# Decoder block: the recurrent state of the preceding tokens built last to first in PSUM, with the conditioning on VectorE beside it

**Trace summary.** The page is one execution under the profiler, slowest core; times in us unless marked ns, Lnnn a source line. Parts: engine busy times, 40 slices in busy tenths (PEclk is TensorE's granted clock), DMA queues, the critical chain, the costliest instruction groups (busy, mean ns, idle before and its releaser), DMA issues. The chain is left out here.

```text
span 4184.1 us, 60498 instructions; the slowest of 8 cores (4149.9 to 4184.1 us)
## 1 busy us (share of the span) xinstructions
PE 3058.2 (73%) x18818; PEld 1664.5 (40%) x18818; DVE 1948.8 (47%) x6146; ACT 1137.0 (27%) x2185; POOL 354.8 (8%) x740
## 2 busy tenths in 40 slices
PE   7666666554554544475028999999999999999996
PEld 6544444332332332332014444444444444444442
DVE  1022222122222122248898777787777875355012
ACT  0133333222222222221023323142331423234120
POOL 0011000111110000010011000011001110001000
PEclk9566667666676776777558999999999999999998
DMA  8699210499960000063013555566555655555554
GB/s 278 150 139 138 58 48 34 52 124 124 128 93 26 13 26 26 13 155 129 21 41 107 144 157 144 162 174 177 148 145 159 171 166 139 154 158 167 152 153 123
DMA packets 222414, 493.10 MB, mean 118 GB/s; under 512 B 43651, under 2 KB 44564, under 8 KB 214806
## 3 DMA queue, kind: packets, MB, share of 16 engines
q1 hardware_dynamic: 199062, 380.15, 30.9%
q0 software_dynamic: 23040, 109.08, 17.7%
HBM read 522.16 MB, written 105.38 MB: 150 GB/s over the span
## 5 line engine op out<-in xcount | busy, mean ns | idle before, releaser
L1212 PE MATMUL ps<-d_h2tt,d_ut 128*128 128x512 bf16 x4096 | 973.7, 381 | 4.7 <-ACT d_gl L1310 3.8
L1225 PE MATMUL ps<-d_vt,d_g 128*128 128x512 bf16 x4096 | 968.6, 380 | 6.8 <-DMA d_vt<-Vbs 6.8
L1212 PEld LDWEIGHTS ps<-d_h2tt,d_ut 128*128 128x128 bf16 x4096 | 400.9, 98 | 489.2 <-issue 13.1
L1310 ACT ACTIVATE d_gl<-ps 128x512 bf16<-128x512 f32 x512 | 305.8, 597 | 924.6 <-PE ps L1212 920.0
L1225 PEld LDWEIGHTS ps<-d_vt,d_g 128*128 128x128 bf16 x4096 | 371.3, 98 | 391.1 <-issue 12.7
L1391 DVE TENSOR_TENSOR d_g<-d_gl,d_g 128x512 bf16<-128x512 bf16 x512 | 219.5, 429 | 483.8 <-ACT d_gl L1310 475.9
L1347 DVE TENSOR_TENSOR d_ohB<-iotab,d_rep 128x2048 bf16<-128x2048 bf16 x256 | 316.3, 1235 | 0.0
L1266 ACT CAST d_g<-ps 128x512 bf16<-128x512 f32 x512 | 294.2, 581 | 53.3 <-PE ps L1194 53.3
L1194 PEld LDWEIGHTS ps<-d_ohA,d_ohB 128*128 128x128 bf16 x4096 | 193.4, 102 | 180.3 <-issue 81.6
L1194 PE MATMUL ps<-d_ohA,d_ohB 128*128 128x64 bf16 x4096 | 210.9, 199 | 68.4 <-DVE d_ohA L1349 66.6
L1346 DVE TENSOR_TENSOR d_ohA<-iotab,d_rep 128x1024 bf16<-128x1024 bf16 x256 | 176.1, 688 | 22.5 <-POOL d_rep L1429 22.1
(11 more groups left out here) (212 smaller groups left out, 3544.2 us busy)
## 6 DMA issues: line engine op xcount, KB each, us to landing
d_ut<-UTs SPq DMA_DIRECT2D x512, 256.0 KB, 2.7
d_vt<-Vbs SPq DMA_DIRECT2D x512, 256.0 KB, 2.9
UTs<-put POOLq DMA_DIRECT2D x128, 256.0 KB, 17.6
Vbs<-pv POOLq DMA_DIRECT2D x128, 256.0 KB, 19.8
m_stage<-ada_w SPq DMA_DIRECT2D x12, 2048.0 KB, 10.3
f_xt<-x_pre SPq DMA_DIRECT2D x24, 1024.0 KB, 6.9
scs<-r_ssb SPq DMA_DIRECT2D x16, 1024.0 KB, 5.2
sq<-scs POOLq DMA_DIRECT2D x128, 128.0 KB, 3.3
```

The costliest lines, as they stand in the source:

```text
L1212: mm = e.matmul(bk(sbank(u, i)), lhsT=uv[:, c8, :], rhs=h2v[:, c8, :], start=(c8 == 0), stop=(c8 == 7))
L1225: mm = e.matmul(bk(b0 + j), lhsT=act[:, i, j * 128:(j + 1) * 128], rhs=vv[:, i % 2, :], start=(i == 0), stop=(i == HB - 1))
L1310: e.activation(out=gl[i % 2][:], in_=bk(sbank(u, i)), func=AF.Gelu).then_inc(a_gelu, 1)
```

**Timings so far.**

- time, median of 3 runs: 4180.32 us (4176.44 to 4489.38)
- the profiled execution's own time: 4185.6 us
- its span, slowest core: 4184.1 us (the cores: 4149.9 to 4184.1)
- TensorE busy, of the span: 3058.2 us (73%)
- VectorE: 1948.8 us (47%)
- ScalarE: 1137.0 us (27%)
- mean granted clock of that core: 0.821

**Task.**

```python
mod = silu(c) @ ada_w + ada_b
shift1, scale1, gate1, shift2, scale2, gate2 = split(mod, 6)
h = rmsnorm(x, norm1_g) * (1 + scale1) + shift1
q, k, v, g, p, a_lr = split(h @ w_in, IN_SPLITS)         # 256, 256, 512, 512, 512, 16 columns
log_a = log_sigmoid(a_lr @ gla_gate_w + gla_gate_b) / 16
o = gla(q, k, v, log_a)           # 4 heads; state = state * decay + k_t (x) v_t over all preceding tokens
o = rmsnorm(o, gla_norm_g) * silu(g)
x = x + gate1 * (concat(o, causal_pool(p)) @ w_out)
h = rmsnorm(x, norm2_g) * (1 + scale2) + shift2
x = x + gate2 * peer(h)           # 8 heads, product keys, top 16 of 16384 experts
out = rmsnorm(x, final_g)
```

**Modification.** The preceding tiles are taken one at a time, last to first. Since the sum runs backwards, what a token's key is scaled by is the decay of all tokens behind it, kept as a running sum in one PSUM bank (`cumulate`, `complete`), and no state is rescaled. The values are not projected per tile: with v = h @ Wv, the kernel sums key (x) normalized token (256 x 1024, four PSUM banks, `outer`) and the keys alone (`key_sum`) over all 48 tiles, applies gain and shift once to the sums, and multiplies by Wv once at the end. The gain is folded into the key weights, the shift into a bias row, and the gate's two small matrices are multiplied into one of 256 columns beside the keys, so one projection of 512 columns gives keys and gate. The conditioning is done on VectorE from transposed weights (`column`, one of 48 columns from one 512 KB load): 16 ahead of the tiles, 32 among them. The weights are cast to bf16 by GpSimd's DMAs; 8 pairs of expert tables are converted in this stage and 120 beside the own tokens. Semaphores now live to the end of the kernel. The host passes the transposed conditioning weights, c repeated over the partitions, and the transposed gate columns.

```diff
--- before.py
+++ after.py
...
-    c_col = din("c_col", [128, 8])
-    ada_w = din("ada_w", [D, 6 * D])
+    c_rep = din("c_rep", [128, D])
+    adaT = din("adaT", [48, 128, D])
...
-        def phase_mod():
...
         def phase_prefix():
...
+            NX, NXN, NA = 4, 6, 4
...
+            def ada_slot(j):
+                return (j - 16) * 3 // 2 if j >= 16 else -1
...
+                    def load_ada(j):
+                        if j >= NA:
+                            e.wait_ge(v_ad, j - NA + 1)
+                        e.dma_start(out=adt[j % NA][:], in_=adaT[j]).then_inc(s_ad[j % NA], 16)
+                    def load_x(n):
+                        if n >= NX:
+                            e.wait_ge(v_xn, n - NX + 1)
+                        t = NPRE - 1 - n
+                        e.dma_start(out=xt[n % NX][:], in_=x_pre[t * 128:(t + 1) * 128, :]).then_inc(s_x[n % NX], 16)
+                    e.dma_start(out=crep[:], in_=c_rep).then_inc(s_c, 16)
+                    for j in range(NA):
+                        load_ada(j)
+                    e.dma_start(out=waTs[:], in_=waT).then_inc(s_wk, 16)
+                    e.dma_start(out=gw[:], in_=gw17).then_inc(s_wk, 16)
+                    e.dma_start(out=gbr[:], in_=gw17[16:17, :]).then_inc(s_wk, 16)
+                    e.dma_start(out=wkzf3[:, :, 0:256], in_=wiv[:, :, 256:512]).then_inc(s_wk, 16)
+                    for j in range(NA, 8):
+                        load_ada(j)
+                    for dst, src in ((cs, cst), (cs2, cst2), (gngr, gng_rep), (pscs, pscT), (n1s, n1g), (n2s, n2g), (abT, ada_bT)):
+                        e.dma_start(out=dst[:], in_=src).then_inc(s_const, 16)
+                    for j in range(8, 16):
+                        load_ada(j)
+                    for n in range(NX):
+                        load_x(n)
+                    j = 16
+                    for n in range(NPRE):
+                        while j < 48 and ada_slot(j) <= n:
+                            load_ada(j)
+                            j += 1
+                        if n + NX < NPRE:
+                            load_x(n + NX)
...
+                @block.gpsimd
+                def _(e):
+                    e.wait_ge(v_pre, GAIN)
+                    for c in range(8):
+                        e.dma_start(out=winb[:, c, :], in_=wiv[:, c, :]).then_inc(s_win, 16)
+                    e.wait_ge(p_S, 20)
+                    for c in range(8):
+                        e.dma_start(out=woutb[:, c, :], in_=wov[:, c, :]).then_inc(s_wout, 16)
+                    e.dma_start(out=pwb[:].rearrange("p (g d) -> p g d", g=4), in_=pool_w.rearrange("g c d -> c g d")).then_inc(s_wout, 16)
+                    e.wait_ge(p_S, 32)
+                    convert(e, 0, 8)
...
+                    def turn(n):
+                        e.wait_ge(v_xn, n + 1)
+                        if n:
+                            e.wait_ge(a_ev, n)
+                            e.wait_ge(v_ev, n)
+                        for c in range(8):
+                            tr = e.transpose(out=bkb(7)[:, c * 128:(c + 1) * 128], in_=xn[n % NXN][:, c * 128:(c + 1) * 128], identity=identb[:])
+                        tr.then_inc(p_T, 1)
+                    def project(n):
+                        e.wait_ge(a_ev, n + 1)
+                        e.wait_ge(v_ev, n + 1)
+                        if n >= 2:
+                            e.wait_ge(v_kst, n - 1)
+                        b = bk(4 + n % 2)
+                        for c in range(8):
+                            e.matmul(b, lhsT=xT[n % 2][:, c * 128:(c + 1) * 128], rhs=wkz3[:, c, :], start=(c == 0), stop=False)
+                        e.matmul(b, lhsT=avgb[:], rhs=shiftb[:], start=False, stop=True).then_inc(p_kz, 1)
+                    def key_sum(n):
+                        e.wait_ge(v_kst, n + 1)
+                        e.matmul(bk(6)[:, 256:512], lhsT=onesb[:], rhs=kst[n % 2][:], start=False, stop=True, skip_group_check=True).then_inc(p_ks, 1)
+                    def outer(n):
+                        for hf in range(2):
+                            for dh in range(2):
+                                mm = e.matmul(bk(hf * 2 + dh), lhsT=kst[n % 2][:, hf * 128:(hf + 1) * 128], rhs=xn[n % NXN][:, dh * 512:(dh + 1) * 512],
+                                              start=(n == 0), stop=(n == NPRE - 1), skip_group_check=True)
+                        mm.then_inc(p_S, 1)
+                    def cumulate(n):
+                        e.wait_ge(a_sp, n + 1)
+                        e.matmul(bk(6)[:, 0:256], lhsT=cs[:, C_LATER:C_LATER + 128], rhs=spt[n % 2][:], start=False, stop=True, skip_group_check=True).then_inc(p_cum, 1)
+                    def complete(n):
+                        e.wait_ge(a_er, n + 1)
+                        e.matmul(bk(6)[:, 0:256], lhsT=cs[:, C_CAUS:C_CAUS + 128], rhs=spt[n % 2][:], start=False, stop=True, skip_group_check=True)
+                    e.wait_ge(s_wk, 64)
+                    for c in range(8):
+                        mm = e.matmul(bk(4 + c // 2)[:, (c % 2) * 256:(c % 2 + 1) * 256], lhsT=waTs[:, c * 128:(c + 1) * 128], rhs=gw[0:16, :], start=True, stop=True)
+                    mm.then_inc(p_wz, 1)
+                    e.wait_ge(v_pre, SHIFTS)
+                    for c in range(8):
+                        e.matmul(bk(0), lhsT=shrep[:, c * 128:(c + 1) * 128], rhs=wkzf3[:, c, :], start=(c == 0), stop=False)
+                    e.matmul(bk(0)[:, 256:512], lhsT=cs[0:1, C_ONES:C_ONES + 128], rhs=gbr[:], start=False, stop=True).then_inc(p_shift, 1)
+                    e.wait_ge(v_pre, SET)
+                    turn(0)
+                    turn(1)
+                    e.wait_ge(v_pre, WEIGHTS)
+                    e.wait_ge(v_pre, LOW)
+                    project(0)
+                    for n in range(NPRE + 1):
+                        if n + 2 < NPRE:
+                            turn(n + 2)
+                        if n + 1 < NPRE:
+                            project(n + 1)
+                        if n:
+                            key_sum(n - 1)
+                        if n < NPRE:
+                            cumulate(n)
+                        if n:
+                            outer(n - 1)
+                        if n + 1 < NPRE:
+                            complete(n)
+                    e.wait_ge(s_win, 16 * 8)
+                    e.wait_ge(v_pre, LAST)
+                    for c in range(8):
+                        mm = e.matmul(bk(7), lhsT=hl[:, c * 128:(c + 1) * 128], rhs=winb[:, c, 1536:2048], start=(c == 0), stop=(c == 7))
+                    mm.then_inc(p_pl, 1)
+                    e.wait_ge(a_S, 2)
+                    e.wait_ge(v_S, 2)
+                    for c in range(8):
+                        for hf in range(2):
+                            tr = e.transpose(out=bk((4, 5, 0, 1)[c // 2])[:, (c % 2) * 256 + hf * 128:(c % 2) * 256 + (hf + 1) * 128],
+                                             in_=Sf[hf][:, c * 128:(c + 1) * 128], identity=ident)
+                        if c % 2:
+                            tr.then_inc(p_ST, 1)
+                    for k in range(16):
+                        e.wait_ge(v_dg, k + 1)
+                        if k >= 8:
+                            e.wait_ge(v_gt, 1 + (k % 8) // 4)
+                        e.matmul(bk(2 + (k % 8) // 4)[:, (k % 4) * 128:(k % 4 + 1) * 128], lhsT=cs[:, C_ONES:C_ONES + 128], rhs=dg[k % 2][:], start=True, stop=True).then_inc(p_gt, 1)
+                    e.wait_ge(v_ST, 8)
+                    for h in range(4):
+                        for c in range(8):
+                            mm = e.matmul(bk(6)[0:64, h * 128:(h + 1) * 128], lhsT=ST3[:, c, h * 64:(h + 1) * 64], rhs=winb[:, c, 512 + h * 128:512 + (h + 1) * 128],
+                                          start=(c == 0), stop=(c == 7))
+                    mm.then_inc(p_st, 1)
...
+                    def norm(n):
+                        q = n % 4
+                        e.wait_ge(s_x[n % NX], 16 * (n // NX + 1))
+                        if n >= 4:
+                            e.wait_ge(v_xn, n - 3)
+                        if n:
+                            e.wait_ge(a_nm, 3 * n)
+                        e.activation(out=junk[:], in_=xt[n % NX][:], func=AF.Square, accum_out=ssq[:, q:q + 1]).then_inc(a_nm, 1)
+                        e.wait_ge(a_nm, 3 * n + 1)
+                        e.activation(out=ssq[:, 4 + q:5 + q], in_=ssq[:, q:q + 1], func=AF.Ln, scale=1.0 / D, bias=epsc[:, 0:1]).then_inc(a_nm, 1)
+                        e.wait_ge(a_nm, 3 * n + 2)
+                        e.activation(out=ssq[:, 8 + q:9 + q], in_=ssq[:, 4 + q:5 + q], func=AF.Exp, scale=-0.5).then_inc(a_nm, 1)
+                    def evac(n):
+                        e.wait_ge(p_T, n + 1)
+                        if n == 2:
+                            e.wait_ge(v_pre, LAST)
+                        if n >= 2:
+                            e.wait_ge(p_kz, n - 1)
```

(246 more changed lines are left out.)

152 lines of the change are left out of this document (26 added, 126 removed).

**Effect.** Change in run time: -10.2%.

The kernel takes 3754.94 us against 4178.38 (medians of 4 runs each). The ratio is 0.898, 95% interval 0.894 to 0.902, about 427 us less; it leaves out one run of each kernel (4489.38 and 3873.34 us), in the latter of which one die had a lower granted clock (0.827 to 0.835). The profiled execution took 3739.19 us, its slowest core 3737.5 us.

What follows compares the result with a forecast made beforehand. Stages run in sequence, so the time ahead of the own tokens counts fully: start 75, 48 tiles at 6.3 us (302) and finish 32 put their start near 409, 383 us earlier, giving 3797 us, range 3740 to 3875.

Steps and rivals of the forecast that it cites:

- That what is saved ahead of the own tokens is saved at the end: Whole kernel: stages run one behind another, so own tokens starting 383 us earlier shorten the end equally, unless later work slows.
- The sum: Time ahead of the own tokens: start about 75, tile loop 302 and finish 32 us, so own tokens start near 409.
- A pace of 6.3 us a tile, 302 us for the loop: Loop over 48 preceding tiles: most of it at the higher clock with a denser TensorE stream, 6.3 us each, 302 in all.
- 4.5 us of TensorE time at full clock: TensorE per preceding tile: transposes, projection, outer products, float32 matmuls and key sum take 4.5 us, 8.2 at the low clock.
- ScalarE, forecast at 4 us a tile: ScalarE per preceding tile: a square, its read, two small steps, a copy and three exponentials take about 4 us.
- 3.5 was forecast: VectorE per preceding tile: about 3.5 us of work.
- The start of 75 us: Ahead of the tile loop: 16 columns of conditioning from 8.4 MB, then the float32 shift row, take about 75 us.
- The finish of 32 us: Between the tile loop and the own tokens: the finish takes 32 us.
- Weight casts and conversions sharing the queues: Preceding tiles: loads take 3.1 us a tile, but weight casts and eight conversions share the queues early and late.
- The 36 conversions moved beside the own tokens: Own-token stage: the 36 conversions moved behind the own tokens' start cost nothing; TensorE's matmul rate hardly depends on DMA load.
- The rival, each tile's steps in series at 12.6 us and 4100 us in all: Tile loop: PSUM waits put steps in series, 12.6 us a tile, 4100 in all, no gain; within two per cent 0.02.
- The rival of a low clock throughout, or full queues, at 8 us a tile: Tile loop: low clock throughout or full DMA queues give 8 us a tile and about 3880 us; no separate chance given.

**Why the prediction was right.**

The forecast was 3797 us, range 3740 to 3875, faster with 0.97; the measured median is 3754.94, and the profiled execution, 3739.19, lies just below the range.

**The main cause.** The tiles of the preceding tokens now overlap. With the kernel's instructions kept and the steps of each tile merely put in series, the own tokens started at 577 us instead of 337, and the kernel took 3994.19 us in its profiled execution instead of 3739.19: 241 of the 444 us gained ahead of the own tokens are order, with the clock that comes with it. TensorE's idle time in the loop went from 230 us to 34, and the granted clock from 0.66 to 0.94. In the new form sums lie in PSUM, and only the running decay links one tile to the next. That this form was needed for the overlap is not shown: no run overlapped the tiles with the old arithmetic, and in the old loop only 3.4 of TensorE's 230 idle us ended with the state update. The other 203 us net are the conditioning taken out of its own stage (the tiles' first projection starts at 60 us where the stage alone ended at 176), against a finish of 30 us that did not exist, and some 118 us by which the loop is shorter even with its steps in series. This last term is only a remainder: 203 = 116 - 30 + 118 (rounded). By the traces it is about half idle time (230 us before, 170 with the new steps in series) and half busy time (373 and 311). Of the old idle time 135 us ended with the next pair's normalized tokens from ScalarE; with the new steps in series, where ScalarE's squares run three tiles ahead and VectorE does the scaling, TensorE waits for transposed tokens (77 us), gate (58) and decay (32) instead. Which change (squares ahead, gate detour, value copies, state update) gives how much was not run.

**That what is saved ahead of the own tokens is saved at the end: right.** The stages run one behind the other. On the slowest core of each kernel the own tokens start 453 us earlier and the kernel ends 447 us earlier; own tokens took 994 and 993 us to the first load of routing, routing 364 and 366, the dense stage 2034 and 2040.

**The sum: its terms were 70 us too long, the median only 42.** Forecast were 75 + 302 + 32 = 409 us ahead of the own tokens, and it took 60 + 249 + 30 = 339. The profiled execution came out 58 us below the forecast. The median came out nearer by a chance of the cores: in the two executions that set it (3751.82 and 3758.05 us) cores 4 and 5 ended at 3742 to 3756 us with a mean clock of 0.850 to 0.852, and the other six at 3710 to 3737 with 0.858 to 0.861.

**A pace of 6.3 us a tile, 302 us for the loop: the mis-sized term.** It measured 249 us, 5.2 a tile. The parts were nearly right: 4.5 us of TensorE time at full clock was forecast, an undisturbed tile takes 4.32, and one with four more matmuls 5.09. Too much was added for the low clock and for full queues. From 100 to 150 us ScalarE, forecast at 4 us a tile, is busy for 34.6 of 50 us, 3.0 a tile, and hides behind TensorE; VectorE's 27.5 of 50 is 2.4 a tile, where 3.5 was forecast. The Trainium skill, TensorE: Matmul & The Clock Gate, Part 1, says that the clock is throttled by default and that activity releases it. The traces agree: 0.66 with TensorE busy for 373 of 603 us, 0.94 with 215 of 249.

**The start of 75 us: 15 too long.** Sixteen columns were summed at 45 us, each 1.23 us of VectorE, behind loads at 257 to 292 GB/s; the float32 shift row took 9.3 us. **The finish of 32 us: it took 30.**

**Weight casts and conversions sharing the queues: right, and not small.** Without the eight pairs of conversions the own tokens started 23.3 us earlier. In the changed kernel ScalarE waited 15.65 us for one tile's x there, whose load took 28.9 us where the median one takes 9.0. Together with the pace of 4.32 us, 48 tiles would be 207 us; the loop took 42 more, 34 of them TensorE's idle time, nearly all of it in stretches in which the DMA engines were 0.93 to 1.02 busy: from 60 to 100 us, beside the cast of the input weights, and from 225 to 275, beside the conversions. The share alone does not tell when a tile waits: from 150 to 200 us it was 0.94, and TensorE was busy for 49.9 of 50 us. What the cast alone costs was not run.

**The 36 conversions moved beside the own tokens: free, as forecast.** That stage took 993 us with a DMA share of 0.65 and 994 with 0.47.

**The rival, each tile's steps in series at 12.6 us and 4100 us in all:** it did not come about. When it was made to happen, a tile took about 10 us and the kernel 3994.19, not 4100: the 12.6 us were the old kernel's pace. The rival of a low clock throughout, or full queues, at 8 us a tile, did not come about either: 5.2 us at a clock of 0.94.

**What the interleaved conditioning is worth.** With all 48 columns ahead of the tiles the own tokens started 46.7 us later: the tiles began about 60 us later and the loop shrank by some 14.

**What to carry to other kernels.**

A recurrence can be put in a form in which the carried quantity is a plain sum (here by going backwards with the decay as a running sum, and by summing key times token before the value matrix): the sum stays in PSUM, and little links one tile to the next. But look first at what TensorE waits for: in the old loop it was the next tokens' normalization, queued on ScalarE behind the gate steps (135 us), and hardly the carried state (3.4 us). Fill TensorE's in-order stream with the work of neighbouring tiles in such an order that each round trip to another engine is covered by one block of matmuls; in this kernel that paid twice, in idle time and in clock. Bulk transfers that nobody waits for belong beside a stage that loads little: eight pairs cost 23.3 us beside the streaming loads and nothing beside the own tokens.

**What the runs showed of the hardware.**

In the kernel with the outer products doubled, TensorE was busy for 49.7 to 50.0 of 50 us on all eight cores from 100 to 150 us and again to 200. Six of them kept a granted clock of 1.00 (2.4 GHz); cores 4 and 5 had 0.81, between the two levels, and took 6.18 us a tile instead of 5.09. Cores 6 and 7 of the same die stayed at 1.00. The doubling did not set this off: on both cores the clock was 0.81 already from 56 to 60 us, and their first outer products started at 74.8 and 73.7 us. Core 4:

```profile
56.00:60.00 4.00, 4.00 (x9) 1.45 (x7) 0.00 (x0) 0.00 (x0) 0.00 (x0) 0.81 0.97 184
```

Its float32 shift row took 11.0 us there, against 9.33 on core 1 of the changed kernel. In two executions of the changed kernel without this edit, too, cores 4 and 5 alone had a lower mean clock (0.850 to 0.852, the others 0.858 to 0.861). Why these two cores is open.

The Trainium skill, TensorE: Matmul & The Clock Gate, Part 1, tells of a limiter that takes a whole die to 13/16 of the clock, 0.81, once three of its cores run dense matmuls. The value agrees with the 0.81 measured; that the whole die takes part doesn't in this run, and in the changed kernel's profiled execution all eight cores kept 1.00 from 100 to 150 us at 49.6 to 49.9 busy us of 50.
